# Attention bias loaded per head pair into two small buffers, between the weight loads of one queue

## The chip, the core and the metric

The kernel runs on one core of a Trainium2 chip (trn2). The core has a matrix engine (TensorE, PE in the profile), a vector engine (VectorE, DVE), a scalar engine (ScalarE, ACT), GpSimd (POOL) and a queue engine (SyncE, SP) that only issues transfers and waits. They run their own instruction streams in order and meet at semaphores. The metric is device time in microseconds of one launch.

## What is computed

Two encoder layers over 512 tokens of width 1024, all in float32: each is a pre-norm token mixer with a residual add, then a pre-norm MLP with squared ReLU and a residual add; a last RMS norm follows.

- Layer 0 mixes with 2-D neighbourhood attention: 16 heads of 64, tokens on a grid of 8 rows by 64 columns. A query sees all 8 rows and 16 columns. To each score a learned bias `rpb[h, dr, dc]` is added before the softmax.
- Layer 1 mixes with sliding-window attention: 16 query heads on 4 key/value heads, a window of 128 to either side, a T5 bias by bucketed distance from a table of 32 x 16, and a sink logit per head in the softmax's denominator.

```
s = einsum(q, k_window) + bias ;  p = softmax(s) ;  o = p @ v_window      # layer 0, per head
s = where(mask, q @ k + t5_bias, min) ;  m = max(max(s), sink)            # layer 1, per head
p = exp(s - m) / (sum(exp(s - m)) + exp(sink - m)) ;  o = p @ v
```

## The kernel before

**Weights.** All weights form one stream of 180 chunks of 128 x 1024 floats (512 KB). SP loads chunk c into raw buffer c mod 2 (`load_weights`, line 225) once chunk c-2 has been split. ScalarE rounds a chunk to its high part (line 613, needs the chunk landed and the use of chunk c-2 over), VectorE subtracts for the low part (line 830), and TensorE makes each product as three matmuls, high by high, low by high, high by low (lines 323 to 325). Chunks 0 to 23 are the first attention's projections, 24 to 31 its output projection, 32 to 95 the first MLP, 96 to 107 (`CH_SW` = 96) the second attention's projections, 108 to 115 its output projection, and the rest the second MLP.

**First attention.** Steps m = 0 to 8; step m computes the projections of head pair m (chunks 3m to 3m+2) and beside it attends with pair m-1. Per head: scores on TensorE (`na_scores`), adding the bias and taking the maximum on VectorE (`na_logits`, line 894), exponents on ScalarE, scaling by the sums on VectorE, transposes on TensorE (line 408), their split into high and low, and the product with the values. The order on each engine is written out by hand in `na_step`, one per engine. VectorE splits chunk 4 (end of step 0) before it takes the first logits.

**Bias of the first attention.** GpSimd clears a padded table inside the bias buffer, SP loads `rpb` into it and stores 16 shifted copies to DRAM (line 241). Then SP loads all 16 heads into `bias_all`, one issue for each of 8 grid rows (lines 245 to 249), in runs of 384 floats. These stand in SP's queue after weight chunk 3 and before chunk 4. For each head GpSimd adds the column mask (four instructions, line 277) into one buffer `bias_masked`, waiting for all of the load and for the logits of the head before.

**Bias of the second attention.** When the first attention is over, GpSimd stores 16 shifted rows of the T5 bias to DRAM (line 291), loads all 16 heads into the same `bias_all` (line 295), and later copies each head and its sinks to small tiles (lines 304 to 306).

**Second attention.** Steps m = 1 to 8; step m attends with pair m-1 in four units n = 0 to 3, beside chunks CH_SW+4+m (its second half) and CH_SW+5+m (its first half). The stream of each unit is logits on VectorE (line 1013), two exponents and one sink exponent on ScalarE (line 751; the last raises `probs_made`), scaling, transposes, split, value product. ScalarE's order is in its `sw_step` (line 770): for n = 3, after the exponents of the unit, `split_weights(m + (CH_SW + 6))`, and then the next step's exponents.

```
    if n == 3:
        split_weights(m + (CH_SW + 6))
```

VectorE makes the low part of that chunk in the next step at n = 0, right after the first logits (its `sw_step`, line 1054). TensorE's `sw_step` (line 542) takes, for each n, the transposes of the unit before, one block of projection, the scores of the unit after, another block, and the value product of the unit before.

Of the kernel before, what the change touches and what calls it, by code (L numbers as in the profile page):

```python
# [22 lines left out]
P = 128  # L23
# [74 lines left out]
def encoder(nc, xT, wstream, gains, rpb, sinks, rel_table, na_mask, onehot, out):  # L98
# [3 lines left out]
    with ExitStack() as ctx:  # L102
        def sb(name, shape, dt=F32):
            return ctx.enter_context(nc.sbuf_tensor(name, shape, dt))
# [10 lines left out]
        k_hi, k_lo = sb("k_hi", [P, 2, SEQ], F32R), sb("k_lo", [P, 2, SEQ], F32R)  # L115
        v_hi, v_lo = sb("v_hi", [P, 8, P], F32R), sb("v_lo", [P, 8, P], F32R)
        pt_hi, pt_lo = sb("pt_hi", [P, 8, P], F32R), sb("pt_lo", [P, 8, P], F32R)
        bias = sb("bias_all", [P, HEADS, BAND])
        probs = sb("probs", [P, 2 * UNIT])
        vT = sb("vT", [P, SEQ])  # L120
        bias_m = sb("bias_masked", [P, QT, WC, ROWS])
        onehot_sb = sb("onehot_sb", [32, RELS])
        sqsum = sb("sqsum", [P, SEQ])
        rstd = sb("rstd", [P, SEQ])
# [11 lines left out]
        rpb_pad = bias[0:HEADS, 0:3, :].rearrange("p a b -> p (a b)")[:, 0:RPB_R * PITCH]  # L136
        rpb_pad = rpb_pad.rearrange("p (r c) -> p r c", c=PITCH)
        t5_row = vT[0:HEADS, :]

        sw_bias = bias_m.rearrange("p a b c -> p (a b c)").rearrange("p (h n) -> p h n", h=2)  # L140
        sw_sink, sw_nsink = sb("sw_sink", [P, 2]), sb("sw_nsink", [P, 2])
# [12 lines left out]
        na_bias_landed, t5_bias_landed, y_stored = sem("na_bias_landed"), sem("t5_bias_landed"), sem("y_stored")  # L154
# [104 lines left out]
        @block.gpsimd  # L259
        def _(pool):  # L260
            nc.gpsimd.memset(rpb_pad, 0.0).then_inc(pool_filled, 1)
# [5 lines left out]
            pool.dma_start(table[:], rel_table).then_inc(table_landed, 16)  # L267
            pool.dma_start(onehot_sb[:], onehot).then_inc(table_landed, 16)
            pool.dma_start(sink[:], sinks.partition_broadcast(P)).then_inc(consts_landed, 16)
            pool.wait_ge(na_bias_landed, 16 * ROWS)  # L270
            pool.wait_ge(consts_landed, 16 * 2)

            def masked_bias(h):

                rows = bias[:, h.v, :].rearrange("p (r u) -> p r u", u=BIASC)
                for j in range(QT):
                    ins = nc.gpsimd.tensor_tensor(bias_m[:, j, :, :].rearrange("p c r -> p r c"),  # L277
                                                  rows[:, :, U0[j]:U0[j] + WC],
                                                  mask[:, j:j + 1, :].to_broadcast([P, ROWS, WC]), ALU.add)
                ins.then_inc(bias_made, 1)  # L280

            masked_bias(At(0))
            with pool.Fori(1, HEADS) as i:
                pool.wait_ge(logits_made, i)
                masked_bias(At(0, 1, i))


            pool.wait_ge(bias_made, HEADS)
# [3 lines left out]
            pool.wait_ge(t5_stored, 16 * QC)  # L292
            for a in range(P // QC):
                at = P - QC - QC * a
                pool.dma_start(bias[QC * a:QC * (a + 1), :, :], t5_dram[:, :, at:at + BAND]
                               ).then_inc(t5_bias_landed, 16)

            pool.wait_ge(nsink_made, 1)
            pool.wait_ge(t5_bias_landed, 16 * P // QC)

            def head_bias(pair, hh):

                head = pair * 2 + hh
                nc.gpsimd.tensor_copy(sw_bias[:, hh, 0:BAND], bias[:, head.v, :])
                nc.gpsimd.tensor_copy(sw_sink[:, hh:hh + 1], sink[:, bass.ds(head.v, 1)])
                nc.gpsimd.tensor_copy(sw_nsink[:, hh:hh + 1], nsink[:, bass.ds(head.v, 1)]).then_inc(bias_made, 1)

            pool.wait_ge(logits_made, UNITS_NA)
            head_bias(At(0), 0)
            head_bias(At(0), 1)  # L310
            with pool.Fori(1, PAIRS) as i:
                for hh in range(2):
                    pair = At(0, 1, i)

                    pool.wait_ge(probs_made, sw_unit(pair, 2 * hh - 2).v)
                    head_bias(pair, hh)


        @block.tensor
# [287 lines left out]
        def _(act):  # L607
# [143 lines left out]
            def sw_exp(p, n, tile):  # L751

                i, kb, nb = SW_TILES[n % 2][tile]
                if tile == 0:
                    act.wait_ge(first_logits, (p * 4 + (n + 1)).v)
                else:
                    act.wait_ge(logits_made, (sw_unit(p, n) + 1).v)
                exponent(sw_probs(n, tile, nb), n % 2, tile)
                if tile == 1:
                    hh = n // 2  # L760
                    nc.scalar.activation(esink[:, n % 2, 0:2], nmax[:, n % 2, 0:2], ACT.Exp,
                                         bias=sw_sink[:, hh:hh + 1]).then_inc(probs_made, 1)

            def sw_pt_high(p, n):
                pt_high(sw_unit(p, n), UNIT // P)
# [61 lines left out]
        def _(dve):  # L827
# [66 lines left out]
            def na_logits(p, hh):  # L894
                unit = p * 2 + hh
                dve.wait_ge(scores_done, (unit + 1).v)
                dve.wait_ge(bias_made, (unit + 1).v)
                if unit.a >= 1:
                    dve.wait_ge(pt_done, unit.v)
                dve.sem_inc(logits_begun, 1)  # L900
                for j in range(QT):
                    ins = logits(na_probs[:, j, :], s_ps[:, j // 2, 256 * (j % 2):256 * (j % 2 + 1)],
                                 bias_m[:, j, :, :].rearrange("p c r -> p (c r)"), -LOWEST, hh, j)
                ins.then_inc(logits_made, 1)

            def na_scale_probs(p, hh):
# [105 lines left out]

            def sw_logits(p, n):
                unit, hh = sw_unit(p, n), n // 2
                head = p * 2 + hh
                dve.wait_ge(scores_done, (unit + 1).v)
                dve.wait_ge(bias_made, (head + (HEADS + 1)).v)
                dve.wait_ge(pt_done, (unit + -1).v)
                dve.sem_inc(logits_begun, 1)
                for tile, (i, kb, nb) in enumerate(SW_TILES[n % 2]):  # L1020
                    at = (kb - i + 1) * P
                    ins = logits(sw_probs(n, tile, nb), s_ps[:, tile, 0:nb * P], sw_bias[:, hh, at:at + nb * P],
                                 sw_nsink[:, hh:hh + 1], n % 2, tile)
# [201 lines left out]
```

## Time and profile before

| | us |
|---|---|
| median of 3 runs | 1224.3 |
| lowest and highest run | 1221.53, 1231.15 |
| span of the profiled execution | 1223.9 |
| TensorE busy in it | 1161.7 (95%) |
| VectorE, ScalarE, GpSimd busy | 647.8, 473.5, 77.2 |

The profiled execution has no other time than its span, from its first to its last instruction; it lies 0.4 us under the median of the runs. Matmuls are pipelined, so that a busy TensorE is not one at its peak, but where it shows no instruction it stands still. Times in the rows are counted from the start of the span. The granted clock is given as a share of 2.4 GHz.

### The profile page before, as it was taken

The page shows a single profiled execution, that of the slowest core. Times are in us where ns is not written, and L with a number is a line of the kernel's source. Part 1 is how long each engine was busy: PE and PEld are TensorE (multiplying, and loading weights), DVE is VectorE, ACT ScalarE, POOL GpSimd, SP SyncE. Part 2 cuts the span into 40 slices and gives each one's busy share as a digit, 9 for nine tenths or more (in the row PEclk, how much of TensorE's full clock was granted, in tenths as well). Part 3 has the DMA queues.
Part 4 walks back from the last instruction along what each step waited for, and adds up shares of the span by engine and source line. Part 5 has one row for each costly group of instructions (what it writes and reads, how often), then busy time and mean ns, then how long its engine had stood idle before and what let it go on. Part 6 is the DMA issues. An engine that isn't in the chain of part 4 may idle for free.

```text
span 1223.9 us, 17101 instructions
## 1 busy us (share of the span) xinstructions
PE 1161.7 (95%) x5940; PEld 954.2 (78%) x5940; DVE 647.8 (53%) x1075; ACT 473.5 (39%) x809; POOL 77.2 (6%) x147
## 2 busy tenths in 40 slices
PE   6389999997999999999999999999999999999995
PEld 4278888885788888888888787878888888888883
DVE  6167777755545223444444688876544232444334
ACT  5145454543434212343332566654444122343220
POOL 1022221131000000000000011100000000000000
PEclk9789999998999999999999999999999999999997
DMA  8911112229432322322323111112222323223221
GB/s 184 120 70 52 69 51 69 69 69 145 114 102 86 103 93 97 103 88 100 101 88 103 53 35 34 35 35 86 103 91 97 104 86 103 99 90 103 89 100 69
DMA packets 36465, 106.72 MB, mean 87 GB/s; under 512 B 8224, under 2 KB 10672, under 8 KB 36432
## 3 DMA queue, kind: packets, MB, share of 16 engines
q1 hardware_dynamic: 34752, 102.49, 27.2%
q0 software_dynamic: 1536, 3.76, 2.3%
q8 instruction: 21, 0.34, 0.1%
q14 instruction: 12, 0.10, 0.0%
q10 hardware_dynamic: 144, 0.02, 0.0%
HBM read 102.92 MB, written 3.34 MB: 87 GB/s over the span
## 4 chain that ended last, share of the span: by engine, by line
PE 87%; DVE 4%; DMA 3%; issue 3%; SPq 2%; ACT 2%; DVEq 0%; ACTq 0%
PE acc L323 25%; PE acc L325 24%; PE acc L324 24%; PE s_ps L323 3%; DMA w_raw<-in_wstream 2%; PE s_ps L324 2%; PE s_ps L325 2%; PE pt_ps L516 1%; PE o_ps L323 1%; PE o_ps L325 1%; PE o_ps L324 1%; PE pt_ps L408 1%; SPq L241 1%; DVE rstd L852 1%; DVE w_lo L830 1%
## 5 line engine op out<-in xcount | busy, mean ns | idle before, releaser
L613 ACT CAST w_hi<-w_raw 128x1024 fp32r<-128x1024 f32 x180 | 189.1, 1051 | 482.4 <-PE acc L325 425.4
L323 PE MATMUL acc<-h_hi,w_hi 128*128 128x512 f32 x800 | 323.7, 405 | 20.6 <-DVE sqsum L847 11.6
L830 DVE TENSOR_TENSOR w_lo<-w_raw,w_hi 128x1024 fp32r<-128x1024 f32 x180 | 220.5, 1225 | 186.5 <-ACT w_hi L613 186.4
L325 PE MATMUL acc<-h_hi,w_lo 128*128 128x512 f32 x800 | 313.5, 392 | 0.0
L324 PE MATMUL acc<-h_lo,w_hi 128*128 128x512 f32 x800 | 313.5, 392 | 0.0
L323 PE MATMUL acc<-u_hi,w_hi 128*128 128x512 f32 x608 | 238.2, 392 | 0.9 <-DVE w_lo L830 0.9
L325 PE MATMUL acc<-u_hi,w_lo 128*128 128x512 f32 x608 | 236.7, 389 | 0.0
L324 PE MATMUL acc<-u_lo,w_hi 128*128 128x512 f32 x608 | 236.6, 389 | 0.0
L323 PEld LDWEIGHTS acc<-h_hi,w_hi 128*128 128x128 f32 x800 | 151.3, 189 | 61.7 <-issue 25.9
L325 PEld LDWEIGHTS acc<-h_hi,w_lo 128*128 128x128 f32 x800 | 151.3, 189 | 32.2
L324 PEld LDWEIGHTS acc<-h_lo,w_hi 128*128 128x128 f32 x800 | 151.6, 189 | 29.4 <-issue 1.2
L858 DVE SCALAR_TENSOR_TENSOR scaled<-acc,rstd 128x512 f32<-128x512 f32 x90 | 62.1, 690 | 145.0 <-PE acc L325 144.2
L323 PEld LDWEIGHTS acc<-u_hi,w_hi 128*128 128x128 f32 x608 | 114.1, 188 | 26.6 <-DVE w_lo L830 2.1
L325 PEld LDWEIGHTS acc<-u_hi,w_lo 128*128 128x128 f32 x608 | 114.1, 188 | 23.8
L324 PEld LDWEIGHTS acc<-u_lo,w_hi 128*128 128x128 f32 x608 | 114.2, 188 | 23.1
L657 ACT ACTIVATE probs<-probs,nmax 128x256 f32<-128x256 f32 (+1 forms) x128 | 67.8, 531 | 50.4 <-DVE nmax L891 50.2
L952 DVE TENSOR_TENSOR x_res<-acc,x_res 128x512 f32 (+1 forms) x40 | 27.6, 690 | 107.0 <-PE acc L325 107.0
L868 DVE TENSOR_TENSOR u_lo<-scaled,u_hi 128x512 f32 (+1 forms) x80 | 55.3, 691 | 12.6 <-ACT u_hi L649 12.2
L277 POOL TENSOR_TENSOR bias_masked<-bias_all,mask 128x256 f32<-128x256 f32 x64 | 45.4, 745 | 196.9 <-DVE nmax L891 144.6
L323 PE MATMUL o_ps<-pt_hi,v_hi 128*64 128x128 f32 x288 | 53.9, 222 | 0.7 <-DVE pt_lo L878 0.7
L325 PE MATMUL o_ps<-pt_hi,v_lo 128*64 128x128 f32 x288 | 53.9, 222 | 0.0
L324 PE MATMUL o_ps<-pt_lo,v_hi 128*64 128x128 f32 x288 | 53.8, 222 | 0.0
(82 smaller groups left out, 1072.3 us busy)
## 6 DMA issues: line engine op xcount, KB each, us to landing
w_raw<-in_wstream SPq DMA_DIRECT2D x180, 512.0 KB, 3.2
bias_all<-rpb_shifted SPq DMA_DIRECT2D x8, 384.0 KB, 19.3
bias_all<-t_shifted POOLq DMA_DIRECT2D x8, 384.0 KB, 19.0
x_res<-in_xT SPq DMA_DIRECT2D x8, 256.0 KB, 5.9
out_y<-x_res SPq DMA_DIRECT2D x8, 256.0 KB, 2.1
rpb_shifted<-bias_all SPq DMA_DIRECT2D x16, 45.0 KB, 2.9
t_shifted<-vT POOLq DMA_DIRECT2D x16, 31.0 KB, 1.8
mask<-in_mask POOLq DMA_DIRECT2D x1, 64.0 KB, 4.1
```

Of the source, the lines that this page charges most:

```text
L241: sp.dma_start(rpb_dram[c], rpb_pad[:, :, QC - 1 - c:QC - 1 - c + BIASC]).then_inc(rpb_stored, 16)
L277: ins = nc.gpsimd.tensor_tensor(bias_m[:, j, :, :].rearrange("p c r -> p r c"), rows[:, :, U0[j]:U0[j] + WC], mask[:, j:j + 1, :].to_broad ...
L323: nc.tensor.matmul(dst, a[0], b[0], start=start, stop=False)
L324: nc.tensor.matmul(dst, a[0], b[1], start=False, stop=False)
L325: return nc.tensor.matmul(dst, a[1], b[0], start=False, stop=stop)
L408: ins = nc.tensor.transpose(pt_ps[:, 2 * j + b, :], na_probs[:, j, b * P:(b + 1) * P], ident[:])
L613: nc.scalar.copy(w_hi[:, c.odd, :], w_raw[:, c.odd, :]).then_inc(w_hi_made, 1)
L657: return nc.scalar.activation(src, src, ACT.Exp, bias=nmax[:, slot, i:i + 1], scale=-1.0, accum_out=rsum[:, slot, i:i + 1])
L830: nc.vector.tensor_tensor(w_lo[:, c.odd, :], w_raw[:, c.odd, :], f32(w_hi[:, c.odd, :]), ALU.subtract).then_inc(w_split, 1)
L858: nc.vector.scalar_tensor_tensor(out=dst, in0=order(acc[g.odd][:]), scalar=factor, in1=order(rstd[:]), op0=op, op1=ALU.mult).then_inc(acc_ ...
L868: nc.vector.tensor_tensor(order[0](dst), order[1](scaled[:, e.odd, :]), order[0](f32(hi)), ALU.subtract).then_inc(tile_split, 1)
L952: nc.vector.tensor_tensor(x[:, k.v, :], acc[g.odd][:], x[:, k.v, :], ALU.add).then_inc(acc_taken, 1)
```

## The change

The buffer for all 16 heads becomes two buffers of one head pair each, used in turn, and the masked bias gets one buffer for each head of a pair. The padded table gets memory of its own. All bias loads are now SP's, eight issues for a pair (16 partitions x 2 heads x 384 floats each), placed at fixed points among the weight loads. In the first attention pair q follows weight chunk 3q (pair 0 stands before chunk 3, pair 1 before chunk 4), and waits until the masks of pair q-2 are added. T5 pairs 0 and 1 stand after chunks 39 and 41. T5 pair p from 2 to 7 stands after weight chunk CH_SW+4+p and before CH_SW+5+p, and waits until the last exponents of pair p-2. The 16 stores of the first table are divided between SP and GpSimd; chunk 1 is loaded after x tile 5, chunk 2 before the stores. GpSimd no longer copies heads; it places a pair's sinks (two small copies). VectorE reads the T5 bias from the pair buffer itself and waits for its landing.

```diff
-        bias = sb("bias_all", [P, HEADS, BAND])
+        bias = sb("bias_pairs", [P, 2, 2, BAND])
-        bias_m = sb("bias_masked", [P, QT, WC, ROWS])
+        bias_m = sb("bias_masked", [P, 2, QT, WC, ROWS])
+        rpb_pad = sb("rpb_pad", [HEADS, RPB_R, PITCH])
...
-            sp.wait_ge(pool_filled, 2)
+            sp.wait_ge(pool_filled, 1)
             sp.dma_start(rpb_pad[:, :, NA_COLS:NA_COLS + RPB_C], rpb).then_inc(rpb_landed, 16)
             for k in range(2, KT):
                 sp.dma_start(x[:, k, :], xT[k]).then_inc(x_landed[k], 16)
-            load_weights(At(1))
+                if k == 5:
+                    load_weights(At(1))
+            load_weights(At(2))
             sp.wait_ge(rpb_landed, 16)
-            for c in range(QC):
+            for c in range(0, QC, 2):
                 sp.dma_start(rpb_dram[c], rpb_pad[:, :, QC - 1 - c:QC - 1 - c + BIASC]).then_inc(rpb_stored, 16)
-            load_weights(At(2))
+
+            def load_na_bias(pair):
+
+                heads = bass.ds((pair * 2).v, 2)
+                if pair.a >= 2 or pair.b:
+                    sp.wait_ge(bias_made, (pair * 2 + -2).v)
+                for r in range(ROWS):
+                    sp.dma_start(bias[QC * r:QC * (r + 1), pair.odd, :, :],
+                                 rpb_dram[:, heads, ROWS - 1 - r:RPB_R - r, :].rearrange("c h r u -> c h (r u)")
+                                 ).then_inc(na_bias_landed[pair.odd], 16)
+
+            def load_t5_bias(pair):
+
+                heads = bass.ds((pair * 2).v, 2)
+                if pair.a >= 2 or pair.b:
+                    sp.wait_ge(probs_made, (pair * 4 + (UNITS_NA - 4)).v)
+                for a in range(P // QC):
+                    at = P - QC - QC * a
+                    sp.dma_start(bias[QC * a:QC * (a + 1), pair.odd, :, :], t5_dram[:, heads, at:at + BAND]
+                                 ).then_inc(t5_bias_landed[pair.odd], 16)
+
+            sp.wait_ge(rpb_stored, 16 * QC // 2)
+            sp.wait_ge(rpb_stored_odd, 16 * QC // 2)
+            load_na_bias(At(0))
             load_weights(At(3))
-            sp.wait_ge(rpb_stored, 16 * QC)
-            for r in range(ROWS):
-
-                sp.dma_start(bias[QC * r:QC * (r + 1), :, :],
-                             rpb_dram[:, :, ROWS - 1 - r:RPB_R - r, :].rearrange("c h r u -> c h (r u)")
-                             ).then_inc(na_bias_landed, 16)
-            with sp.Fori(2, CHUNKS // 2) as i:
+            load_na_bias(At(1))
+            with sp.Fori(0, PAIRS // 2 - 1) as i:
+                for n in range(2):
+                    for c in range(3):
+                        load_weights(At(4 + 3 * n + c, 6, i))
+                    load_na_bias(At(2 + n, 2, i))
+            with sp.Fori(11, 20) as i:
+                for n in range(2):
+                    load_weights(At(n, 2, i))
+            sp.wait_ge(t5_stored, 16 * QC)
+            sp.wait_ge(bias_made, HEADS)
+            load_t5_bias(At(0))
+            load_weights(At(40))
+            load_weights(At(41))
+            load_t5_bias(At(1))
+            with sp.Fori(21, CH_SW // 2 + 3) as i:
+                for n in range(2):
+                    load_weights(At(n, 2, i))
+            with sp.Fori(1, PAIRS // 2) as i:
+                for n in range(2):
+                    load_weights(At(CH_SW + 4 + n, 2, i))
+                    load_t5_bias(At(n, 2, i))
+            with sp.Fori(CH_SW // 2 + 6, CHUNKS // 2) as i:
                 for n in range(2):
                     load_weights(At(n, 2, i))
...
+            pool.wait_ge(rpb_landed, 16)
+            for c in range(1, QC, 2):
+                pool.dma_start(rpb_dram[c], rpb_pad[:, :, QC - 1 - c:QC - 1 - c + BIASC]).then_inc(rpb_stored_odd, 16)
+
+            def masked_bias(pair, hh):
+
+                if hh == 0:
+                    pool.wait_ge(na_bias_landed[pair.odd], ((pair.half + 1) * (16 * ROWS)).v)
+                if pair.a >= 1 or pair.b:
+                    pool.wait_ge(logits_made, (pair * 2 + (hh - 1)).v)
...
+            def place_sinks(pair):
+
+                heads = bass.ds((pair * 2).v, 2)
+                nc.gpsimd.tensor_copy(sw_sink[:, pair.odd, :], sink[:, heads])
+                nc.gpsimd.tensor_copy(sw_nsink[:, pair.odd, :], nsink[:, heads]).then_inc(sinks_placed, 1)
...
             def sw_logits(p, n):
                 unit, hh = sw_unit(p, n), n // 2
-                head = p * 2 + hh
                 dve.wait_ge(scores_done, (unit + 1).v)
-                dve.wait_ge(bias_made, (head + (HEADS + 1)).v)
+                if n == 0:
+                    dve.wait_ge(t5_bias_landed[p.odd], ((p.half + 1) * (16 * P // QC)).v)
+                    dve.wait_ge(sinks_placed, (p + 1).v)
```

## Rows read from the trace of the kernel before

**Rows 1.** Page, part 1: busy time, share of the span, instructions.

```profile
PE 1161.7 (95%) x5940; PEld 954.2 (78%) x5940; DVE 647.8 (53%) x1075; ACT 473.5 (39%) x809; POOL 77.2 (6%) x147
```

**Rows 2.** TensorE's waits: line and releaser, us in total, times, longest.

```profile
PE pt_ps L408 <- DVE probs L912: 24.7, 1, 24.7
...
PE acc L323 <- issue: 8.1, 1, 8.1
```

**Rows 3.** Timeline of SP's queue: start us, us, what it issued, how often.

```profile
6.59 14.34 SPq L241 DMA_DIRECT2D rpb_shifted<-bias_all  x16
...
23.17 6.02 SPq L247 DMA_DIRECT2D bias_all<-rpb_shifted  x8
29.58 39.11 SPq L228 DMA_DIRECT2D w_raw<-in_wstream  x4
```

**Rows 4.** Page, part 6: size of one transfer and median us from issue to landing.

```profile
bias_all<-rpb_shifted SPq DMA_DIRECT2D x8, 384.0 KB, 19.3
```

**Rows 5.** Timelines of TensorE, GpSimd and ScalarE, 33 to 72 us; idle time in brackets.

```profile
34.09 0.38 PE L323 MATMUL s_ps<-k_hi,u_hi 64*128 64x256 f32 x1
...
57.21 2.78 POOL L277 TENSOR_TENSOR bias_masked<-bias_all,mask 128x256 f32<-128x256 f32 x4 [52.36 <-DMA bias_all<-rpb_shifted]
...
58.47 1.04 ACT L613 CAST w_hi<-w_raw 128x1024 fp32r<-128x1024 f32 x1 [26.03 <-DMA w_raw<-in_wstream]
...
66.51 1.97 PE L408 MATMUL pt_ps<-ident,probs 128*128 128x128 f32 x8 [24.69 <-DVE probs L912]
```

**Rows 6.** Windows: stretch, length, busy PE, PEld, DVE, ACT, POOL; granted clock, DMA share, GB/s.

```profile
66.50:69.80 3.30, 3.29 (x14) 2.96 (x15) 2.53 (x4) 1.91 (x3) 0.00 (x0) 0.50 0.09 22
...
303.40:308.70 5.30, 5.22 (x12) 4.13 (x13) 1.93 (x3) 2.05 (x3) 0.00 (x0) 0.50 1.02 129
...
703.16:719.80 16.64, 16.64 (x129) 13.29 (x130) 14.63 (x42) 10.51 (x29) 2.05 (x6) 1.00 0.10 32
```

**Rows 7.** Timelines of GpSimd and ScalarE at the first output projection.

```profile
276.17 4.49 POOL L295 DMA_DIRECT2D bias_all<-t_shifted  x8 [1.59 <-DMA t_shifted<-vT]
...
301.07 1.04 ACT L613 CAST w_hi<-w_raw 128x1024 fp32r<-128x1024 f32 x1 [9.63 <-DMA w_raw<-in_wstream]
```

**Rows 8.** Chain that ended last: start us, us, what; both output projections.

```profile
278.30 1.06 ACT w_hi L613
...
312.57 3.36 DVE rstd L852
...
840.94 1.06 ACT w_hi L613
...
864.40 3.37 DVE rstd L852
```

**Rows 9.** SP's queue: what it waited for, us in total, times, longest.

```profile
SPq L228 <- DVE w_lo L830: 1041.2, 174, 26.7
```

**Rows 10.** Timelines of ScalarE, VectorE and TensorE, second attention, steps 1 to 2.

```profile
703.16 1.04 ACT L613 CAST w_hi<-w_raw 128x1024 fp32r<-128x1024 f32 x1
704.86 0.51 ACT L657 ACTIVATE probs<-probs,nmax 128x256 f32<-128x256 f32 x1 [0.66 <-DVE nmax L891]
...
705.51 0.69 ACT L662 CAST pt_hi<-pt_ps 128x640 fp32r<-128x640 f32 x1
...
706.42 0.81 DVE L878 TENSOR_TENSOR pt_lo<-pt_ps,pt_hi 128x640 fp32r<-128x640 f32 x1
...
707.98 0.23 PE L323 MATMUL o_ps<-pt_hi,v_hi 128*64 128x128 f32 x1
```

**Rows 11.** Lines 247 and 228 (685 to 800 us): issue ns min/median/max; landing us.

```profile
L247 SPq DMA_DIRECT2D bias_all<-rpb_shifted x8: 591/628/1323, 23.2 to 27.9; - x8
...
L228 SPq DMA_DIRECT2D w_raw<-in_wstream x7: 332/333/333, 691.5 to 789.4; - x7
...
DMA to landing us min/median/max: 3.0/3.2/3.4
```

More of the change, by code:

```diff
@@ L134, in encoder @@
         esink, rden = sb("esink", [P, 2, QT]), sb("rden", [P, 2, QT])
-        rpb_pad = bias[0:HEADS, 0:3, :].rearrange("p a b -> p (a b)")[:, 0:RPB_R * PITCH]
-        rpb_pad = rpb_pad.rearrange("p (r c) -> p r c", c=PITCH)
         t5_row = vT[0:HEADS, :]
-        sw_bias = bias_m.rearrange("p a b c -> p (a b c)").rearrange("p (h n) -> p h n", h=2)
-        sw_sink, sw_nsink = sb("sw_sink", [P, 2]), sb("sw_nsink", [P, 2])
+        sw_sink, sw_nsink = sb("sw_sink", [P, 2, 2]), sb("sw_nsink", [P, 2, 2])
         acc = [ctx.enter_context(nc.psum_tensor(f"acc{n}", [P, SEQ], F32)) for n in range(2)]
@@ L153, in encoder @@
         rpb_landed, rpb_stored, t5_stored = sem("rpb_landed"), sem("rpb_stored"), sem("t5_stored")
-        na_bias_landed, t5_bias_landed, y_stored = sem("na_bias_landed"), sem("t5_bias_landed"), sem("y_stored")
+        na_bias_landed = [sem("na_bias_landed0"), sem("na_bias_landed1")]
+        t5_bias_landed = [sem("t5_bias_landed0"), sem("t5_bias_landed1")]
+        y_stored, sinks_placed, rpb_stored_odd = sem("y_stored"), sem("sinks_placed"), sem("rpb_stored_odd")
         filled, pool_filled, ident_made = sem("filled"), sem("pool_filled"), sem("ident_made")
@@ L260, in _ @@
         def _(pool):
-            nc.gpsimd.memset(rpb_pad, 0.0).then_inc(pool_filled, 1)
+            nc.gpsimd.memset(rpb_pad[:], 0.0).then_inc(pool_filled, 1)
             nc.gpsimd.memset(ident[:], 0.0).then_inc(pool_filled, 1)
@@ L266, in _ @@
             pool.dma_start(mask[:], na_mask).then_inc(consts_landed, 16)
[L267 to L275, printed above, removed]
+            pool.wait_ge(rpb_landed, 16)
[6 more added lines that the diff above has]
+                    pool.wait_ge(logits_made, (pair * 2 + (hh - 1)).v)
+                rows = bias[:, pair.odd, hh, :].rearrange("p (r u) -> p r u", u=BIASC)
                 for j in range(QT):
-                    ins = nc.gpsimd.tensor_tensor(bias_m[:, j, :, :].rearrange("p c r -> p r c"),
+                    ins = nc.gpsimd.tensor_tensor(bias_m[:, hh, j, :, :].rearrange("p c r -> p r c"),
                                                   rows[:, :, U0[j]:U0[j] + WC],
@@ L280, in masked_bias @@
                 ins.then_inc(bias_made, 1)
[L282 to L288, printed above, removed]
+            def place_sinks(pair):
+                heads = bass.ds((pair * 2).v, 2)
+                nc.gpsimd.tensor_copy(sw_sink[:, pair.odd, :], sink[:, heads])
+                nc.gpsimd.tensor_copy(sw_nsink[:, pair.odd, :], nsink[:, heads]).then_inc(sinks_placed, 1)
+            pool.dma_start(sink[:], sinks.partition_broadcast(P)).then_inc(consts_landed, 16)
+            pool.dma_start(table[:], rel_table).then_inc(table_landed, 16)
+            pool.dma_start(onehot_sb[:], onehot).then_inc(table_landed, 16)
+            pool.wait_ge(consts_landed, 16 * 2)
+            masked_bias(At(0), 0)
+            masked_bias(At(0), 1)
+            with pool.Fori(0, PAIRS // 2 - 1) as i:
+                for n in range(1, 3):
+                    pair = At(n, 2, i)
+                    masked_bias(pair, 0)
+                    masked_bias(pair, 1)
+            masked_bias(At(PAIRS - 1), 0)
+            masked_bias(At(PAIRS - 1), 1)
             pool.wait_ge(t5_made, 1)
@@ L291, in _ @@
                 pool.dma_start(t5_dram[q], t5_row[:, QC - 1 - q:QC - 1 - q + T5_W]).then_inc(t5_stored, 16)
[L292 to L296, printed above, removed]
-            pool.wait_ge(nsink_made, 1)
[L299 to L316, printed above, removed]
+            pool.wait_ge(nsink_made, 1)
+            for pair in range(2):
+                place_sinks(At(pair))
+            with pool.Fori(1, PAIRS // 2) as i:
+                for n in range(2):
+                    pair = At(n, 2, i)
+                    pool.wait_ge(probs_made, (pair * 4 + (UNITS_NA - 4)).v)
+                    place_sinks(pair)
         @block.tensor
@@ L760, in sw_exp @@
                     hh = n // 2
+                    if n == 0:
+                        act.wait_ge(sinks_placed, (p + 1).v)
                     nc.scalar.activation(esink[:, n % 2, 0:2], nmax[:, n % 2, 0:2], ACT.Exp,
-                                         bias=sw_sink[:, hh:hh + 1]).then_inc(probs_made, 1)
+                                         bias=sw_sink[:, p.odd, hh:hh + 1]).then_inc(probs_made, 1)
             def sw_pt_high(p, n):
@@ L902, in na_logits @@
                     ins = logits(na_probs[:, j, :], s_ps[:, j // 2, 256 * (j % 2):256 * (j % 2 + 1)],
-                                 bias_m[:, j, :, :].rearrange("p c r -> p (c r)"), -LOWEST, hh, j)
+                                 bias_m[:, hh, j, :, :].rearrange("p c r -> p (c r)"), -LOWEST, hh, j)
                 ins.then_inc(logits_made, 1)
@@ L1014, in sw_logits @@
                 unit, hh = sw_unit(p, n), n // 2
-                head = p * 2 + hh
                 dve.wait_ge(scores_done, (unit + 1).v)
-                dve.wait_ge(bias_made, (head + (HEADS + 1)).v)
+                if n == 0:
+                    dve.wait_ge(t5_bias_landed[p.odd], ((p.half + 1) * (16 * P // QC)).v)
+                    dve.wait_ge(sinks_placed, (p + 1).v)
                 dve.wait_ge(pt_done, (unit + -1).v)
@@ L1021, in sw_logits @@
                     at = (kb - i + 1) * P
-                    ins = logits(sw_probs(n, tile, nb), s_ps[:, tile, 0:nb * P], sw_bias[:, hh, at:at + nb * P],
-                                 sw_nsink[:, hh:hh + 1], n % 2, tile)
+                    ins = logits(sw_probs(n, tile, nb), s_ps[:, tile, 0:nb * P], bias[:, p.odd, hh, at:at + nb * P],
+                                 sw_nsink[:, p.odd, hh:hh + 1], n % 2, tile)
                     if tile == 0:
```

## The prediction

> **What bounds the kernel now.** I read first the page's busy shares: TensorE is busy for 1161.7 of 1223.9 us [rows 1]. A change of loads can then move the time only where TensorE stands still or runs at the lower clock. So the next view is what TensorE waited for: two waits stand out, one of 24.7 us before the first transposes of the first attention and one of 8.1 us shown as "issue" before a projection chunk [rows 2]. The other waits there are small.
>
> The first wait. SP's queue in time order [rows 3] shows sixteen stores of the shifted table taking 14.34 us, then eight bias issues from 23.17 to 29.19, then the next weight load. Each of the eight moves 384 KB and lands a median 19.3 us later [rows 4]. GpSimd adds its first mask at 57.21 after 52.36 us of waiting for them; ScalarE's cast of weight chunk 4, whose load is queued behind them, starts at 58.47 after 26.03 us; TensorE resumes at 66.51 [rows 5]. Both waits have one cause: 3 MB in front of everything else. Afterwards TensorE is granted the lower clock, 0.50 (1.2 of 2.4 GHz), for 3.3 us [rows 6].
>
> The second wait. GpSimd issues the 3 MB of T5 bias at 276.17; ScalarE then waits 9.63 us for a weight chunk and casts at 301.07 [rows 7]. The same work occurs once more in the second layer without those loads. From the cast of the projection's first late chunk to the reciprocal of the norm, the chain of waits takes 312.57 - 278.30 = 34.3 us in the first layer and 864.40 - 840.94 = 23.5 us in the second [rows 8].
>
> **The change, part by part.** *First bias.* The stores are divided between two queues, so SP's half should cost about 7 us; GpSimd's eight run beside them. SP's stores then end near 15 to 17 us. Eight issues for pair 0 take 5 us more at the median 0.628 us of the old form [rows 11], landing about 3 us later: about 25 us. Two masks of 2.78 us [rows 5] are done near 31, while the first scores only begin at 34.09 [rows 5]: covered by some 3 us. If that cover went, each late microsecond would delay the first softmax. Weights 3 and 4 now stand behind one pair, 0.4 MB, instead of all; chunk 4 can land near 32, before its buffer of split weights comes free at about 34.1. From its cast to TensorE the old chain took 66.51 - 58.47 = 8.0 us [rows 5], so TensorE gets its operands at about 42.2; it has been idle since 66.51 - 24.69 = 41.8. About 0.4 us of the wait stays. Gone are 24.3 us, and half of the 3.3 us at the lower clock (1.65): **25.9 us**. The reordered x tiles and weights 1 and 2 carry the same bytes; I cost them at nothing (0 to 1 us either way), as they lie beside the first norm.
>
> *Bias pairs in the first attention.* Each following pair is eight issues, 5 us, on SP behind weight 3q for pair q. SP waited 1041.2 us for free weight buffers in 174 loads, 6.0 us each [rows 9], and that wait covers them. The pair's own condition (two heads masked) is met in the middle of the step, before the weight ahead of it can be issued. Cost nothing; without this cover, each pair would pay up to its 5 us. Two masked buffers let GpSimd work one head ahead, which nothing waited for: no gain. The same buffer wait covers T5 pairs 0 and 1 in the first MLP.
>
> *T5 bias out of the projection.* The 3 MB on GpSimd's queue go; the second layer is the row without them: 34.3 - 23.5 = **10.8 us** gained, the lower clock after that wait included.
>
> *T5 pairs 2 to 7, the added wait.* Here SP waits until pair p-2 has raised its last exponent count, issues eight loads, and only then reaches weight chunk CH_SW+5+p. ScalarE asks for exactly that chunk directly behind the exponents that raise the count (line 784, after line 756 to 762): in the old trace the cast at 703.16 had no wait at all [rows 10]. So in each of six steps (pairs 2 to 7, steps 1 to 6) the cast comes late by the issues, the weight's issue and its landing. The issue price is not in the trace: each load has 32 runs of 1536 bytes instead of 256. Bounds are the old bias issue, 0.591 to an average of 6.02 / 8 = 0.75 us [rows 3, 11], and a weight load's 0.333 us [rows 11]; in proportion to the runs (32 of 256) it would even be 0.08. I take the median 0.628, because it is the same three-dimensional form on the same engine. Then 8 x 0.628 = 5.0; 0.39 from the last bias issue to the weight's (29.19 to 29.58 [rows 3]); 3.2 to land [rows 11]: the cast starts 8.6 us late.
>
> Behind the cast stand the next pair's first exponents, then the cast of the transposed probabilities, VectorE's low part, and TensorE's value product. Their reserves in the old step [rows 10]: 0.66 us (cast ends 704.20, exponent 704.86), about 0.2 before the probabilities' cast at 705.51, 0.75 (low part ends 707.23, product starts 707.98). Together 1.6, so TensorE stands 7.0 us. That step is otherwise full: TensorE 16.64 of 16.64 us, VectorE 14.63 [rows 6], so nothing gives the pause back. After it TensorE restarts at 0.50 clock: the rows show 3.3 us after 24.7 idle and 5.3 us after 8.1 idle [rows 2, 6], half of which is lost, 1.65 or 2.65. I take 1.65 and keep 2.65 for the range, because behind this pause a part of the slow stretch lies beside VectorE's work, of which TensorE would have to wait for some anyway. Per step 7.0 + 1.65 = 8.65, times six **51.9 us**. The bias pair itself has a whole step until it is read, and GpSimd's two sink copies go beside it: nothing. Gone are GpSimd's head copies, which nobody waited for.
>
> The Trainium skill, DMA: Bandwidth & Descriptors, section Issuing engines are not separate DMA queues, holds that the sequencer's time to initiate a DMA is usually small relative to the DMA. The rows differ: eight old issues took 6.02 us against 3.2 to land a weight chunk [rows 3, 11]. By that rule taken strictly the issues would be near nothing, the cast about 3.6 us late and the total near 1209; this belongs to the third case below.
>
> **Sum.** 1223.9 - 25.9 - 10.8 + 51.9 = 1239.1 us against the profiled span. That span is 0.4 us under the median of the runs, which is less than their spread, so I predict **1239 us**, slower by 1.2%.
>
> **Rivals.** *A weight load's issue price.* If an issue costs 0.333 whatever it moves, the cast is 8 x 0.333 + 0.39 + 3.2 = 6.3 us late, TensorE stands 4.7, and with the clock a step costs 6.3: 38 us, so 1225. For it: the steady weight loads all cost 0.332 to 0.333 [rows 11], in a quiet queue as here. Against it: the old bias issues never fell under 0.591.
>
> *Price by runs, on the other side.* Issues of 32 runs at 0.08 us make 0.6; the cast is 4.2 us late, TensorE stands 2.6, with the clock 4.3 a step: 26 us, so 1213; if so short a pause costs no clock, 16 us and 1203. The sign turns at about 0.31 us an issue (six steps together 36.7 us); faster by 1% needs under 0.05, or under 0.26 without the clock's loss. For it: 256 runs at 0.6 and 128 at 0.333 lie near one line [rows 11]. Against it: then the 0.4 MB of bias must drain ahead of the weight chunk, which by the old 3 MB in some 30 us is over 3 us.
>
> *The first pair comes late.* If the stores divided between the queues finish no sooner than before (about 23 us), pair 0 lands near 31 and weight 4 at about 37: TensorE's first wait keeps some 3 us more, and 1242 comes out of the main sum, 1228 out of the first rival.
>
> *The added wait does not bite.* If the weight chunk behind the wait were in fact loaded ahead, only the gains remain: 1187. The order of SP's program speaks against it.
>
> **Chances.** Main case 0.46, weight load's price 0.32, price by runs 0.12, first pair late 0.07, no bite 0.03. A change of under 1% (12 us) is about what a measurement of this kernel cannot tell from none. Nearly all of the main case, a little of the second and half of the late pair lie above 1236: slower 0.52. Most of the second, nearly half of the third and the rest of the late pair lie within: 0.38. The rest of the third and the last are faster: 0.10. The range takes in 0.333 us at its low side (1225, and 6 less for smaller reserves or a gentler clock) and at its high side 0.75 us an issue, which adds 6 us, with part of the larger clock loss: 1219 to 1249. The main case alone is 1231 to 1249.
>
> **What would show it.** Right: TensorE's first long wait gone or under 2 us, the first projection as short as the second, six waits of ScalarE's weight cast for the weight load in the second attention, each 6 to 9 us, steps of about 25 instead of 16.6 us, and granted clock under 1.00 there. Wrong: casts there without a wait on the load; or bias issues on SP clearly under 0.3 us, which gives the second or third case; or a first transpose after 44 us, which gives the late pair.

## The result

| | us |
|---|---|
| before, median of 4 runs (1221.53 to 1231.15) | 1227.15 |
| changed, median of 4 runs (1244.72 to 1251.0) | 1246.49 |
| ratio, with its 95% interval | 1.017 [1.013, 1.0211] |
| profiled execution of the changed kernel: time, span | 1246.33, 1244.5 |

The change makes the kernel slower by 1.7%: the interval leaves it at 1.3 to 2.1%. Forecast were 1239 us in a range of 1219 to 1249. Both predicted gains came, and the second attention gave back more than both.

Below are rows of the page of the changed kernel: its span, the busy times [rows 1], the granted clock in 40 slices, and the bias transfers with size and median us to landing [rows 4].

```profile
span 1244.5 us, 17247 instructions
...
PE 1174.7 (94%) x5940; PEld 965.7 (78%) x5940; DVE 646.0 (52%) x1075; ACT 473.9 (38%) x809; POOL 66.6 (5%) x115
...
PEclk9899999999999999999998887889999999999998
...
bias_pairs<-rpb_shifted SPq DMA_DIRECT2D x64, 48.0 KB, 2.1
bias_pairs<-t_shifted SPq DMA_DIRECT2D x64, 48.0 KB, 1.9
```

TensorE is busy for 13.0 us more with the same 5940 matmuls, so they take longer on average. The row of the clock says where: slices 22 to 27, which are 653 to 840 us, the second attention. TensorE's waits of the changed kernel (us in total, times, longest):

```profile
PE o_ps L361 <- DVE pt_lo L918: 40.6, 7, 8.0
...
PE s_ps L361 <- DVE k_lo L908: 2.1, 1, 2.1
```

The 24.7 and 8.1 us of [rows 2] are gone. In their place stands one of 40.6 us, before the value product. Six of its seven waits belong to pairs 2 to 7, 40.0 us together.

The chain that ended last (start us, us, what) gives the marks that divide the span: the product for the T5 table at the end of the first attention (L615), then the statistics of the next three norms (L411).

```profile
240.81 0.53 PE misc_ps L615 x2
255.20 1.06 ACT w_hi L651
...
277.01 0.88 PE misc_ps L411 x2
278.63 3.36 DVE rstd L892
...
626.72 0.86 PE misc_ps L411 x2
...
884.25 0.87 PE misc_ps L411 x2
```

Before, the same marks lie at 263.91, 310.95, 660.63 and 862.78. So the stages moved like this:

| stage | before | changed | difference | predicted |
|---|---|---|---|---|
| start to T5 product | 263.91 | 240.81 | -23.1 | -25.9 |
| T5 product to second norm | 47.04 | 36.20 | -10.8 | -10.8 |
| first MLP | 349.68 | 349.71 | 0.0 | 0 |
| second attention | 202.15 | 257.53 | +55.4 | +51.9 |
| rest | 361.1 | 360.3 | -0.9 | 0 |

From the weight cast to the reciprocal the projection's chain is now 278.63 - 255.20 = 23.4 us, the length that [rows 8] showed in the second layer.

**One step of the second attention.** SP's queue (start us, us, what, how often): each weight load comes directly behind eight bias issues.

```profile
669.57 4.83 SPq L261 DMA_DIRECT2D bias_pairs<-t_shifted  x8
674.60 0.35 SPq L228 DMA_DIRECT2D w_raw<-in_wstream  x1
694.72 5.56 SPq L261 DMA_DIRECT2D bias_pairs<-t_shifted  x8
700.99 0.35 SPq L228 DMA_DIRECT2D w_raw<-in_wstream  x1
721.24 3.82 SPq L261 DMA_DIRECT2D bias_pairs<-t_shifted  x8
```

The timeline of ScalarE, with the idle time before an instruction and its releaser in brackets; [rows 10] had this cast without a wait:

```profile
678.22 1.04 ACT L651 CAST w_hi<-w_raw 128x1024 fp32r<-128x1024 f32 x1 [8.84 <-DMA w_raw<-in_wstream]
...
704.17 1.04 ACT L651 CAST w_hi<-w_raw 128x1024 fp32r<-128x1024 f32 x1 [9.65 <-DMA w_raw<-in_wstream]
```

And the chain of waits through the second of these steps (start us, us, what):

```profile
694.34 0.20 ACT esink L801
694.55 0.07 SPq L261
...
694.72 0.32 SPq L261
...
700.46 0.25 issue
...
700.99 3.16 DMA w_raw<-in_wstream
...
704.17 1.05 ACT w_hi L651
...
705.25 1.23 DVE w_lo L870
706.48 0.75 DVE pt_lo L918
...
707.26 0.37 PE o_ps L361
```

It reads as the prediction had it: the last exponent count (694.34) releases SP, SP issues eight loads, then the weight, the weight lands, ScalarE casts, and only then VectorE and TensorE go on. From the end of that exponent to the cast lie 9.6 us; TensorE stands for 7.97 of them and of what follows, until 707.26. The six casts wait 7.7 to 9.7 us each and start 24.4 to 26.9 us apart, against 16.64 [rows 6].

### The profile page after: what moved, and what is told of

The parts are those of the page before. It is cut to its first block, busy times and chain, and to the rows that moved or that the text cites. A ratio compares the mean times of both kernels' runs of the same rounds, so it can differ in the third digit from the quotient of the medians.

```text
span 1244.5 us, 17247 instructions
## 1 busy us (share of the span) xinstructions
PE 1174.7 (94%) x5940; PEld 965.7 (78%) x5940; DVE 646.0 (52%) x1075; ACT 473.9 (38%) x809; POOL 66.6 (5%) x115
## 4 chain that ended last, share of the span: by engine, by line
PE 86%; DVE 5%; ACT 2%; issue 2%; DMA 2%; SPq 2%; DVEq 0%; ACTq 0%
PE acc L361 25%; PE acc L363 24%; PE acc L362 24%; PE s_ps L361 2%; DMA w_raw<-in_wstream 2%; PE s_ps L363 2%; PE s_ps L362 2%; SPq L261 2%; PE o_ps L361 2%; PE o_ps L363 1%; PE o_ps L362 1%; DVE w_lo L870 1%; PE pt_ps L446 1%; PE pt_ps L554 1%; DVE rstd L892 1%
## 5 line engine op out<-in xcount | busy, mean ns | idle before, releaser
L362 PEld LDWEIGHTS acc<-h_lo,w_hi 128*128 128x128 f32 x800 | 152.7, 191 | 29.5 <-issue 1.2
L362 PEld LDWEIGHTS acc<-u_lo,w_hi 128*128 128x128 f32 x608 | 114.2, 188 | 23.1
L361 PE MATMUL o_ps<-pt_hi,v_hi 128*64 128x128 f32 x288 | 59.0, 236 | 40.6 <-DVE pt_lo L918 40.6
L361 PEld LDWEIGHTS o_ps<-pt_hi,v_hi 128*64 128x64 f32 x288 | 42.0, 146 | 45.5 <-DVE pt_lo L918 43.7
L363 PE MATMUL o_ps<-pt_hi,v_lo 128*64 128x128 f32 x288 | 58.6, 234 | 0.0
L362 PE MATMUL o_ps<-pt_lo,v_hi 128*64 128x128 f32 x288 | 58.6, 234 | 0.0
```

Of the source, the lines that this page charges most:

```text
L361: nc.tensor.matmul(dst, a[0], b[0], start=start, stop=False)
L362: nc.tensor.matmul(dst, a[0], b[1], start=False, stop=False)
L363: return nc.tensor.matmul(dst, a[1], b[0], start=False, stop=stop)
```

## The experiments

The theory: the six steps pay for the wait and the issues that stand ahead of the weight chunk in SP's queue. Rivals: the bias transfers slow the weight's transfer, whichever queue issues them; or only the number of issues counts, and the wait nothing.

**Order alone.** Weight chunk CH_SW+5+p is put ahead of the wait and the issues of pair p; everything else stays.

```diff
+            load_weights(At(CH_SW + 6))
             with sp.Fori(1, PAIRS // 2) as i:
                 for n in range(2):
-                    load_weights(At(CH_SW + 4 + n, 2, i))
+                    load_weights(At(CH_SW + 5 + n, 2, i))
                     load_t5_bias(At(n, 2, i))
-            with sp.Fori(CH_SW // 2 + 6, CHUNKS // 2) as i:
+            load_weights(At(CH_SW + 13))
+            with sp.Fori(CH_SW // 2 + 7, CHUNKS // 2) as i:
```

> Only the places of T5 pairs 2 to 7 in SP's queue move: each now stands behind weight chunk CH_SW+5+p instead of ahead of it. Same loads, same waits, same bytes. Theory (the chunk that ScalarE asks for stands behind the wait): the six waits of the weight cast vanish, steps of the second attention return to 16.6 us, and about 55 us go (the chain of the changed kernel lost 55.4 us between the two output projections): about 1190. Rival (the pair's transfers beside the attention, or the wait for sinks and bias, are what costs): the steps stay near 25 us, and the time within 10 us of 1246.

Measured: 1188.57 us, ratio to before 0.9705 [0.9666, 0.9744]. The same transfers and the same wait, one place later, are worth 57.9 us against the change.

**The wait alone.** The wait stays ahead of the weight chunk, the eight issues go behind it.

```diff
             def load_t5_bias(pair):
...
-                if pair.a >= 2 or pair.b:
-                    sp.wait_ge(probs_made, (pair * 4 + (UNITS_NA - 4)).v)
...
+            load_weights(At(CH_SW + 6))
             with sp.Fori(1, PAIRS // 2) as i:
                 for n in range(2):
-                    load_weights(At(CH_SW + 4 + n, 2, i))
+                    sp.wait_ge(probs_made, (At(n, 2, i) * 4 + (UNITS_NA - 4)).v)
+                    load_weights(At(CH_SW + 5 + n, 2, i))
                     load_t5_bias(At(n, 2, i))
+            load_weights(At(CH_SW + 13))
...
```

> SP still waits for pair p-2's exponents ahead of chunk CH_SW+5+p, but the eight bias issues come behind the chunk. Theory: the cast is late by the wake of SP, the weight's issue and its landing alone, about 3.9 us instead of 8.4; less 1.6 of reserve TensorE stands 2.3 us in each of six steps, and with 1.7 to 2.5 for the lower clock a step loses 4.0 to 4.8: 24 to 29 us over the version with the chunk first, so 1214 to 1219. If so short a pause costs no clock: 14 us, 1204. Rival (the eight issues and transfers are the whole cost, not the wait): as the version with the chunk first, 1190.

Measured: 1213.21 us (six runs), 0.9907 [0.9879, 0.9934], less than 1 us under what was expected.

**Sixteen issues.** Each bias issue is cut into two of 8 partitions; the bytes stay the same. VectorE waits for twice the landings (not shown).

```diff
...
-                    sp.dma_start(bias[QC * a:QC * (a + 1), pair.odd, :, :], t5_dram[:, heads, at:at + BAND]
-                                 ).then_inc(t5_bias_landed[pair.odd], 16)
+                    for half in range(2):
+                        q = slice(QC // 2 * half, QC // 2 * (half + 1))
+                        sp.dma_start(bias[QC * a + q.start:QC * a + q.stop, pair.odd, :, :],
+                                     t5_dram[q, heads, at:at + BAND]).then_inc(t5_bias_landed[pair.odd], 16)
...
```

> Each T5 load of 16 partitions is cut into two of 8, so that 16 issues instead of 8 stand ahead of the chunk, for the same bytes. Theory: eight issues took 3.8 to 5.6 us with the register work between them (mean 4.3), so the cast is later by about 4 us in six steps: 24 us slower than the changed kernel, 1270. Rival (the bytes that must drain, not the issues, set the delay): within 6 us of 1246.

Measured: 1262.79 us, 1.0302 [1.0257, 1.0347], somewhat under what was expected: sixteen issues fill 7.21 to 7.84 us, some 3 more than eight do.

The second attention in the window view, one kernel each: the kernel before, order alone, the wait alone, the change, sixteen issues (stretch, length, busy PE, PEld, DVE, ACT, POOL, granted clock, DMA share, GB/s).

```profile
660.63:862.78 202.15, 200.51 (x1324) 160.31 (x1323) 156.20 (x374) 111.63 (x260) 14.33 (x42) 1.00 0.16 53
```
```profile
624.75:826.89 202.14, 200.50 (x1324) 160.26 (x1323) 155.57 (x374) 111.60 (x260) 1.82 (x12) 1.00 0.22 64
```
```profile
621.86:849.94 228.08, 211.08 (x1323) 168.25 (x1323) 156.28 (x374) 112.00 (x260) 1.84 (x12) 0.95 0.19 57
```
```profile
626.72:884.25 257.53, 215.91 (x1323) 172.05 (x1323) 156.49 (x374) 112.03 (x260) 1.84 (x12) 0.89 0.16 51
```
```profile
625.79:906.41 280.62, 221.29 (x1323) 176.28 (x1323) 156.86 (x374) 112.02 (x260) 1.84 (x12) 0.84 0.15 46
```

Read the lengths and the first busy time together. With the order mended the stage is as long as before, to 0.01 us. The wait alone adds 25.9 us, the eight issues ahead another 29.5, eight more another 23.1. About the same matmuls are busy for 200.5, 211.1, 215.9 and 221.3 us: that part is the clock. The rest is TensorE standing still, which the waits of ScalarE for the weight chunk and of TensorE for the low part show. They follow for the wait alone, the change, and sixteen issues, second attention only (us in total, times, longest).

```profile
ACT w_hi L652 <- DMA w_raw<-in_wstream: 25.5, 6, 5.2
PE o_ps L362 <- DVE pt_lo L919: 16.0, 7, 3.5
```
```profile
ACT w_hi L651 <- DMA w_raw<-in_wstream: 50.2, 6, 9.6
PE o_ps L361 <- DVE pt_lo L918: 40.6, 7, 8.0
```
```profile
ACT w_hi L654 <- DMA w_raw<-in_wstream: 67.9, 6, 11.8
PE o_ps L364 <- DVE pt_lo L921: 58.4, 7, 10.0
```

Each TensorE row holds one short wait outside the six steps (0.7, 0.6 and 0.7 us); without it:

| per step, us | cast late | TensorE stands | difference | lost to the clock | whole step |
|---|---|---|---|---|---|
| wait alone | 4.25 | 2.56 | 1.69 | 1.8 | 4.3 |
| change | 8.36 | 6.66 | 1.70 | 2.6 | 9.2 |
| sixteen issues | 11.3 | 9.6 | 1.7 | 3.5 | 13.1 |

The first two columns are the means of the six waits, each read singly in the timelines, and the third is their difference; the fourth is the extra busy time of TensorE by six; the last is the longer stage by six.

**The issues on GpSimd.** GpSimd waits for the exponents and issues all T5 pairs; SP has only weights there.

```diff
...
-                    load_t5_bias(At(n, 2, i))
...
                     pool.wait_ge(probs_made, (pair * 4 + (UNITS_NA - 4)).v)
                     place_sinks(pair)
+                    load_t5_bias(pair)
...
```

> All T5 pairs are issued by GpSimd, with the same conditions, and SP's queue holds weights alone in the second attention (pairs 0 and 1 then load during the first output projection). Theory (queue order): no wait of the weight cast in the second attention, about 1190, perhaps 1 to 3 us more for 0.8 MB that now load during the projection. Rival (the pairs' transfers take the DMA engines from the weight chunk): part of the six waits stays, since the same bytes move at the same moments: 1200 to 1230.

Measured: 1189.75 us, 0.9721 [0.9687, 0.9754]. The timeline of GpSimd and that of ScalarE:

```profile
681.74 4.75 POOL L344 DMA_DIRECT2D bias_pairs<-t_shifted  x8 [0.43 <-issue]
```
```profile
680.73 1.04 ACT L654 CAST w_hi<-w_raw 128x1024 fp32r<-128x1024 f32 x1
697.26 1.04 ACT L654 CAST w_hi<-w_raw 128x1024 fp32r<-128x1024 f32 x1
```

The same bytes leave at the same point of the step, and the casts have no wait and stand 16.53 us apart. This alone does not show that a weight close behind the bias transfers is not slowed by them, because here SP, with nothing else in its queue, had loaded the asked chunk earlier. That is read in the changed kernel: from the weight's issue to its cast lie 3.62 and 3.18 us in the two steps shown, 3.2 to 3.7 in all six, against 3.0 to 3.4 to land before [rows 11]. So contention between transfers is worth at most some tenths of the 8.4 us; what costs is standing ahead of the weight in one queue. In the run of the wait alone, where the eight transfers start right behind the weight's issue, that stretch is 3.6 to 5.0 us, 4.0 on average: there they slow it, and by this reading some 0.6 us of that run's 4.25 us per step are theirs and not the wait's.

**Each gain alone, on the kernel before.** First, its eight T5 issues of 384 KB are spread over the first MLP:

```diff
             for a in range(P // QC):
                 at = P - QC - QC * a
+                pool.wait_ge(w_split, 44 + 4 * a)
```

> The kernel before, with one edit: GpSimd issues its eight T5 loads of 384 KB one by one during the first MLP, each after four more weight splits, instead of all eight in the first output projection. Theory for the second gain: 10.8 us go from the kernel before, the projection takes 23.5 us as in the second layer. Rival (that projection is slower for another reason, such as the T5 product, its stores or colder code): less than 4 us go, and the wait of 9.6 us of the weight cast stays.

Measured: 1215.25 us, 0.9924 [0.9895, 0.9953]. From the T5 product to the second norm's statistics it takes 296.07 - 259.85 = 36.2 us, as the change does.

Second, only the neighbourhood bias is loaded by pairs between the weights, into the old buffer, with the old stores and masks:

```diff
...
+            sp.wait_ge(rpb_stored, 16 * QC)
+            load_na_bias(At(0))
             load_weights(At(3))
-            sp.wait_ge(rpb_stored, 16 * QC)
-            for r in range(ROWS):
...
+            load_na_bias(At(1))
+            with sp.Fori(0, PAIRS // 2 - 1) as i:
+                for n in range(2):
+                    for c in range(3):
+                        load_weights(At(4 + 3 * n + c, 6, i))
+                    load_na_bias(At(2 + n, 2, i))
...
```

> The kernel before with its large buffers, single masked buffer and GpSimd's T5 loads, but the first bias loaded pair by pair at the places of the changed kernel; the stores stay on SP and the x tiles and weights 1 and 2 as before. Theory for the first gain (3 MB ahead of chunk 4): about 23 us faster than the kernel before, up to 3 less since the stores are not divided. Rival (the second masked buffer or the divided stores bring it): under 10 us.

Measured: 1197.92 us, 0.9783 [0.975, 0.9816], 26.6 us less, a few more than expected; 25.8 of them lie ahead of the T5 product (238.15 against 263.91). This kernel has neither the second masked buffer nor the divided stores, so the first gain needs neither. The two gains alone make 26.6 + 9.3 = 35.9 us; order alone, which has both, gains 38.1. They add up, within the intervals.

**Chunk 3 first.** In the changed kernel weight chunk 3 goes ahead of bias pair 0 and of the wait for the stores.

```diff
+            load_weights(At(3))
             sp.wait_ge(rpb_stored, 16 * QC // 2)
             sp.wait_ge(rpb_stored_odd, 16 * QC // 2)
             load_na_bias(At(0))
-            load_weights(At(3))
             load_na_bias(At(1))
```

> Weight chunk 3 is loaded ahead of the wait for the stored table and of pair 0. Theory on the first gain, which came out 23.1 us instead of 25.9: chunk 3 stood behind pair 0, ScalarE's cast waited 4.4 us for it, TensorE 2.1, and the lower clock followed. Then 3 to 4 us go: 1242 to 1243, TensorE's wait before the first scores is gone and the granted clock stays at 1.00 between 35 and 45 us. Rival (the first scores wait for something else, such as the first bias pair): no change beyond 1 us.

Measured: 1243.22 us (1239.06 to 1246.54), 1.0161 [1.0115, 1.0207]. Its interval overlaps that of the change: on the time this is inconclusive. The trace agrees with the mechanism. In the change the cast of chunk 3 and the first scores stand so:

```profile
30.29 1.06 ACT L651 CAST w_hi<-w_raw 128x1024 fp32r<-128x1024 f32 x1 [4.43 <-DMA w_raw<-in_wstream]
...
34.81 0.38 PE L361 MATMUL s_ps<-k_hi,u_hi 64*128 64x256 f32 x1 [2.07 <-DVE k_lo L908]
```

and with chunk 3 first the cast stands earlier, and TensorE's wait for the low part of k is gone:

```profile
25.77 1.06 ACT L651 CAST w_hi<-w_raw 128x1024 fp32r<-128x1024 f32 x1 [0.67 <-PE acc L363]
```

This cast is earlier than in any of the five traces that have the old order (28.59 to 30.44 us), and it no longer waits for the weight. That TensorE has no wait there proves less: one of those five has none either.

**Both orders mended.** The edit of order alone, and in the first attention too each pair stands one weight chunk later: pair q follows chunk 3q+1 instead of 3q (pair 0 chunk 3, pair 1 chunk 4).

```diff
+            load_weights(At(3))
             sp.wait_ge(rpb_stored, 16 * QC // 2)
             sp.wait_ge(rpb_stored_odd, 16 * QC // 2)
             load_na_bias(At(0))
-            load_weights(At(3))
+            load_weights(At(4))
             load_na_bias(At(1))
             with sp.Fori(0, PAIRS // 2 - 1) as i:
                 for n in range(2):
                     for c in range(3):
-                        load_weights(At(4 + 3 * n + c, 6, i))
+                        load_weights(At(5 + 3 * n + c, 6, i))
                     load_na_bias(At(2 + n, 2, i))
+            load_weights(At(23))
...
```

> The changed kernel with each bias pair one weight chunk later in SP's queue, in both attentions: T5 pair p behind CH_SW+5+p, first-attention pair q behind chunk 3q+1, chunk 3 ahead of the wait for the stored table and chunk 4 ahead of pair 1. Theory: both losses go, about 1186 to 1187, faster than the kernel before by 3.2%. Rival (a later pair in the first attention is now late for its masks): steps of the first attention longer than 25.7 us and more than 1190.

Measured: 1186.12 us (1185.23 to 1186.59), 0.9685 [0.9651, 0.9718]: it beats both kernels. Against order alone and the issues on GpSimd the intervals overlap, so between these three nothing is decided.

## Why the prediction held, and where its steps did not

**Right in its main case.** The sign, the place and the mechanism came out as written: six casts that wait for the weight load (one of them 9.65 us, above the 6 to 9 named), the steps of about 25 us, the granted clock under 1.00 there, the first long wait gone, the first projection as short as the second. Order alone shows the cause: with the weight ahead of the wait the 55.4 us vanish whole. The case that the added wait does not bite, 1187 us, is what that one edit makes of it.

**The stand per step** was forecast at 8.6 us late less 1.6 of reserve, 7.0. It is 8.36 less 1.70, 6.66. The reserve is the best-tested number of the case: it came out as 1.69, 1.70 and 1.7 at three latenesses, and three small gaps in an undisturbed step [rows 10] had given it.

**The clock's term was mis-sized**: 1.65 us per step forecast, 2.6 measured. The 2.65 that was kept for the range was right. The reason given for the smaller value, that a part of the slow stretch would lie beside VectorE's work, is not borne out: TensorE's extra busy time stays in the step whole. In six steps this is 5.5 us of the total. Even the 2.56 us pause of the wait alone costs 1.8 us of clock; "so short a pause costs no clock", the 1203 us of the third case, falls.

**The issue's price was wrong, the sum of eight nearly right by luck.** The T5 issues of the changed kernel by their durations (ns, least, median, most; first and last start):

```profile
L261 SPq DMA_DIRECT2D bias_pairs<-t_shifted x64: 316/317/1666, 298.6 to 800.7; - x64
L261 SPq MOVE bias_pairs<-t_shifted x48: 29/29/29, 669.5 to 800.6; - x48
L261 SPq FUSED_REGOPS  x42: 37/37/65, 669.4 to 800.0; - x42
```

One issue takes 0.317 us, not 0.628: the rival of a weight load's price (0.333) had the unit right. But in the loop SP also computes each address, the issues start 0.50 us apart, and eight fill 3.8 us, not 8 x 0.333 = 2.7. Single longer issues, up to 1.67 us, raise two of the six steps to 4.83 and 5.56 us, and the mean to 4.33. The register work is not a plain addition: pairs 0 and 1 stand outside the loop and have none, and there one issue takes longer and eight fill nearly as much (SP's queue, and the durations from 290 to 320 us):

```profile
298.55 3.61 SPq L261 DMA_DIRECT2D bias_pairs<-t_shifted  x8
```
```profile
L261 SPq DMA_DIRECT2D bias_pairs<-t_shifted x16: 342/423/433, 298.6 to 312.4; - x16
```

So the forecast's 5.0 us came near 4.33 because a unit twice too high stood in for gaps and long issues that were not in it. With 0.2 us from the exponents to SP's first issue, 0.4 to the weight's issue and 3.4 to its cast, the 4.33 make the 8.4 late. The total of the rival of a weight load's price, 1225, is 21 us too low: it left out what lies between the issues and the longer ones among them (six steps of 4.33 - 2.7, 10 us) and took the small clock term (5.5) and the large first gain (2.8); the rest is in smaller terms. Issues by their runs (0.08 us) fall too: neither 32 runs nor, in sixteen issues, 16 runs came near that.

The Trainium skill, DMA: Bandwidth & Descriptors, section Issuing engines are not separate DMA queues, holds the time to initiate a DMA to be usually small relative to the DMA. For one DMA the trace agrees: 0.317 us to issue against a median of 1.9 us to landing. The prediction's "the rows differ" set eight issues against another transfer, which is not that comparison; what counted here is the eight issues in sequence, 4.33 us, ahead of a weight that needs 3.4 from its issue to its cast.

**The first gain** was forecast at 25.9 us and is 23.1 in the profiled execution. The step that failed is "SP's stores then end near 15 to 17 us". SP's queue of the changed kernel [rows 3]:

```profile
6.94 12.22 SPq L242 DMA_DIRECT2D rpb_shifted<-rpb_pad  x8
22.64 3.60 SPq L250 DMA_DIRECT2D bias_pairs<-rpb_shifted  x8
26.29 0.42 SPq L228 DMA_DIRECT2D w_raw<-in_wstream  x1
```

Eight stores take 12.22 us, hardly less than sixteen did, and the first bias issue starts at 22.64, as late as the old one. That is the condition of the rival "the first pair comes late", and its 3 us less is what this execution shows; TensorE's transposes start at 45.55, past the 44 named as its mark. But its mechanism is another one: it is not the bias that is late, but weight chunk 3 behind it, and with it the scores. And it is not the same in each execution. With identical code up to there, the T5 product lies at 235.65, 235.97, 238.83, 239.87 and 240.81 in five traces, with waits before the first scores of 0, 0.5, 1.8, 2.7 and 2.1 us and the first bias issue at 21.01, 21.32, 22.97, 21.80 and 22.64; the kernel before spreads as well (263.91, and 259.85 in the one with T5 paced). So 25.9 lies inside what the code does. Why the stores end earlier in one execution than in another stays open, and so does why the longest of these waits is not behind the latest issue.

**The sum.** In spans: -23.1 - 10.8 + 55.4 - 0.9 = +20.6 us, against -25.9 - 10.8 + 51.9 = +15.2 forecast. The clock (5.5) and the first wait (2.8) were forecast too low, the stands (2.0) and the end (0.9) too high, so errors of both signs meet in the total. The 1246.33 us of the profiled execution hold another 1.8 us outside its span; the forecast took the span of the kernel before for its time and left this out.

## What to carry to other kernels

In a queue that issues in order, a wait is paid by everything behind it: before you place a load that waits for late work, look whether the next load behind it is needed at that same moment, and let that one go first. Nothing else had to change here: one place in the queue turned 1.7% slower into 3% faster. A pause on a full engine costs the lateness less the reserves along the chain, and on TensorE the clock on top, which was a quarter to two fifths of the step's loss here.

## What was not expected of the hardware

- An issue of 16 partitions x 2 x 384 floats (32 runs) takes 0.317 us in a loop where one of 256 runs took 0.628 [rows 11], and 0.423 us outside the loop, with no address computed. With the register work between them eight in the loop fill 3.8 us, and up to 5.56 where single issues are longer; the longest took 1.67.
- The clock's cost does not stay at one size: 1.8, 2.6 and 3.5 us for pauses of 2.56, 6.66 and 9.6 us on the same work.
- At the start, a 2.07 us wait before the scores is followed by a granted clock of 0.61 in the next 3.4 us, a part of them at the lower level (0.50 [rows 6]), and the executions with a wait of 0.5 us or none show 1.00 from 30 to 45 us. The three executions with waits of 1.8 to 2.7 us reach the T5 product 2.9 to 5.2 us later than those two. That the lower clock is what makes more of the wait than its length is not shown apart from the other differences between executions.

The window view of the changed kernel for that stretch (columns as above):

```profile
34.80:38.20 3.40, 3.39 (x17) 3.17 (x18) 2.96 (x8) 0.39 (x1) 0.57 (x1) 0.61 0.38 134
```
